# RWKV-7 inverse on TensorE: only the kept half of each level's columns is computed and merged

**Trace summary.** How to read it: one execution, slowest core, us unless ns; L and a number is a source line. 1 busy time by engine, 2 the same in 40 slices (tenths; PEclk the granted TensorE clock), 3 DMA queues, 4 the chain that set the end, 5 groups by cost and what they waited for, 6 DMA issues and landing times. The chain is left out here.

```text
span 3248.6 us, 65770 instructions
## 1 busy us (share of the span) xinstructions
PE 3002.5 (92%) x27928; PEld 2401.2 (74%) x27928; DVE 1790.9 (55%) x3385; ACT 1271.8 (39%) x2314; POOL 63.4 (2%) x36
## 2 busy tenths in 40 slices
PE   8897999999998999999899999888889899999998
PEld 6665767776676777776677877788888887778776
DVE  3555565623366345566554655556666665453465
ACT  4344343321144355555544444322222225443224
POOL 0000000000000010011000000000000000000000
PEclk9998999999999999999999999999999999999999
DMA  3000111242234614222333323431212225431114
GB/s 115 20 20 18 35 33 48 71 155 73 64 116 140 194 41 99 67 74 74 81 81 110 113 102 136 154 133 36 75 36 91 74 77 198 135 116 52 33 58 150
DMA packets 143973, 284.23 MB, mean 87 GB/s; under 512 B 43313, under 2 KB 84289, under 8 KB 142145
## 3 DMA queue, kind: packets, MB, share of 16 engines
q1 hardware_dynamic: 143680, 280.04, 27.3%
HBM read 222.79 MB, written 57.21 MB: 86 GB/s over the span
## 5 line engine op out<-in xcount | busy, mean ns | idle before, releaser
L215 PE MATMUL ps<-xs,wparts 128*128 128x512 f32 (+1 forms) x1664 | 694.4, 417 | 10.7 <-DVE xs L1421 9.6
L217 PE MATMUL ps<-xs,wparts 128*128 128x512 f32 (+1 forms) x1664 | 653.1, 393 | 0.0
L216 PE MATMUL ps<-xs,wparts 128*128 128x512 f32 (+1 forms) x1664 | 652.4, 392 | 0.0
L283 DVE TENSOR_TENSOR wparts<-wring,wparts 128x1024 fp32r<-128x1024 f32 x248 | 304.0, 1226 | 322.2 <-ACT wparts L275 298.5
L215 PEld LDWEIGHTS ps<-xs,wparts 128*128 128x128 f32 (+1 forms) x1664 | 312.7, 188 | 125.8 <-issue 62.5
L275 ACT ACTIVATE wparts<-wring 128x1024 fp32r<-128x1024 f32 x248 | 262.9, 1060 | 277.4 <-PE ps L217 214.6
L217 PEld LDWEIGHTS ps<-xs,wparts 128*128 128x128 f32 (+1 forms) x1664 | 312.4, 188 | 71.0
L216 PEld LDWEIGHTS ps<-xs,wparts 128*128 128x128 f32 (+1 forms) x1664 | 313.5, 188 | 60.3 <-issue 4.5
L2201 ACT ACTIVATE Pm<-Pm,ml 128x128 f32<-128x128 f32 (+1 forms) x384 | 167.9, 439 | 153.9 <-DVE ml L2269 153.8
L2269 DVE CUSTOM_DVE_ANT_0 Pm<-ps,mask 128x128 f32<-128x128 f32 (+1 forms) x384 | 110.9, 349 | 166.6 <-PE ps L2104 166.4
L2577 ACT ACTIVATE M<-ps 128x256 f32<-128x256 f32 x160 | 61.5, 384 | 255.4 <-PE ps L2376 246.5
(11 more groups left out here) (399 smaller groups left out, 5362.9 us busy)
## 6 DMA issues: line engine op xcount, KB each, us to landing
wring<-in_wo SPq DMA_DIRECT2D x96, 512.0 KB, 3.6
ops<-rw SPq DMA_DIRECT2D x32, 640.0 KB, 5.8
wring<-in_w SPq DMA_DIRECT2D x39, 512.0 KB, 3.5
wring<-in_w2u SPq DMA_DIRECT2D x33, 512.0 KB, 4.2
wring<-in_wg SPq DMA_DIRECT2D x24, 512.0 KB, 3.8
wring<-in_w2v SPq DMA_DIRECT2D x24, 512.0 KB, 4.1
wring<-in_w2a SPq DMA_DIRECT2D x24, 512.0 KB, 5.7
MB<-wst SPq DMA_DIRECT2D x48, 256.0 KB, 5.1
```

Of the source, the lines that this page charges most:

```text
L215: nc.tensor.matmul(out, a, c, start=start, stop=False)
L216: nc.tensor.matmul(out, b, c, start=False, stop=False)
L217: return nc.tensor.matmul(out, a, d, start=False, stop=stop)
L283: K.nc.vector.tensor_tensor(W.part(i, 1), W.raw(i), W.part(i, 0).bitcast(F32), ALU.subtract).then_inc(*K.dve.done("w_lo", W.first + i))
```

**Timings so far.**

- time, median of 3 runs: 3256.51 us (3255.3 to 3262.45)
- profiled execution, its time and its span: 3249.92 us, 3248.6 us
- PE busy / weight loads / DVE / ACT over the span: 92% / 74% / 55% / 39%
- granted TensorE clock over the span: 0.976
- 2115 to 2655 us (chains and stages woven): PE busy / DVE busy: 474 of 540 us / 352 of 540 us
- all instructions of `tiles` (L2376) on the chain that ended last: 11% of the span
- matmul instructions of the inverse's levels: ps<-XX,mb / ps<-XX,M / ps<-M,XX: 2560 / 2560 / 2048

**Computes.**

```python
def step(state, inp):
    r_t, w_t, k_t, v_t, av_t, bv_t = inp
    sa = jnp.einsum('bhvk,bhk->bhv', state, av_t)
    state = (state * w_t[:, :, None, :] + sa[..., None] * bv_t[:, :, None, :]
             + v_t[..., None] * k_t[:, :, None, :])
    return state, jnp.einsum('bhvk,bhk->bhv', state, r_t)

xs = tuple(t.astype(jnp.float32).transpose(1, 0, 2, 3)
           for t in (r_h, w_h, k_h, v_h, -kk, kk * a_h))
_, y = lax.scan(step, s0, xs)     # 1024 tokens, 16 heads of 64
```

**Patch.** At level l only half of the columns of each product are kept by the merge: the right block of each pair of blocks for XT, the left one for X. The new code computes only these. `halves` takes every second block of 2^l columns of the moving operand (64 columns become 32, in runs of 2^l), so the results lie packed in the bank: 128 columns for `m1_mm`, 256 for `xt_mm`. ScalarE writes the packed M1 back into every second block of M1, whose other blocks hold zero from a memset at the start. `both_halves` is one strided view on the kept blocks of XT and X, into which one copy_predicated merges 256 elements of each partition where it was 512; the masks are packed likewise, so the constant loaded and converted to bytes grows from 768 to 1344 columns. At level 5 `corner` multiplies only the 32x32 corners that aren't zero or aren't dropped, and the merge takes 128 elements where it was 256. The number of matmul instructions stays.

```diff
--- before.py
+++ after.py
@@ -2354,11 +2354,12 @@
     B.MB, B.MK = sb("mb_", [128, 2, 2, 4, 2, 64]), sb("mk_", [128, 2, 2, 4, 2, 64])
     B.XX, B.M1 = sb("XX", [128, 2, 2, 2, 4, 64]), sb("M1", [128, 2, 4, 64])
     B.Kn, B.Vn, B.Bn = [sb(n, [128, 2, 2, 4, 64]) for n in ("Kn", "Vn", "Bn")]
-    B.cols, B.lm64, B.c2 = sb("cols3", [128, 96]), sb("lm64", [128, 6, 2, 64], U8), sb("c2", [128, 320])
+    B.cols, B.lm64, B.c2 = sb("cols3", [128, 96]), sb("lm64", [128, 1344], U8), sb("c2", [128, 320])
     B.ST, B.zu, B.ys = sb("ST", [128, 2, 2, 64]), sb("zu", [128, 2, 3, 64]), sb("ys", [128, 2, 32])
     B.fin = sb("fin", [128, 2, 1024])
     B.Y2, B.bg = sb("Y", [128, 2, 2, 16, 64]), sb("bg", [128, 2, 2048])
-    B.wide = B.fin[:, 0, 0:768]
+    B.wide = B.fin[:, :, :].rearrange("p s t -> p (s t)")[:, 0:1344]
+    B.half = [None] + [B.lm64[:, 64 + 256 * l:320 + 256 * l] for l in range(5)]
     B.mAR, B.stack = B.c2[:, 0:128], B.c2[:, 256:320]
     B.lnw, B.lnb = B.cols[:, 48:56], B.cols[:, 56:64]
     return B
@@ -2374,6 +2375,16 @@
 
     for rr in RH:
         a = nc.tensor.matmul(out[rr], lhs[rr], rhs[rr], start=start, stop=stop, skip_group_check=True)
+    return a
+
+
+def corner(nc, out, lhs, rhs, lower):
+
+
+    for rr in (0, 64):
+        i, o = rr + 32 * lower, rr + 32 - 32 * lower
+        a = nc.tensor.matmul(out[o:o + 32], lhs[i:i + 32], rhs[i:i + 32], start=True, stop=True,
+                             tile_position=(i, o), skip_group_check=True)
     return a
 
 
@@ -2402,7 +2413,7 @@
     for s in range(2):
         yield from ops_load(K, A, B, s, 0)
     nc.sync.dma_start(B.c2[:, :], A["c2c"][:, 0:320]).then_inc(*sp.done("c2c", by=16))
-    nc.sync.dma_start(B.wide, A["lm"][:, 896:1664]).then_inc(*sp.done("lm_load", 1, by=16))
+    nc.sync.dma_start(B.wide, A["lm"][:, 896:2240]).then_inc(*sp.done("lm_load", 1, by=16))
     nc.sync.dma_start(B.cols[:, :], A["c2"]).then_inc(*sp.done("c2", 1, by=16))
     for n in range(1, ND):
         for s in range(2):
@@ -2441,6 +2452,17 @@
     j, g = divmod(n, 4)
     K.nc.sync.dma_start(B.ops[:, s, n % ND, :], A["rw"][2 * j + s][:, half(g, 1280)]).then_inc(
         *K.sp.done("ops_load", s, n, slot=2 * (n % ND) + s, by=16))
+def halves(x, l, right):
+
+    return x.rearrange("p (n x b) -> p n x b", x=2, b=1 << l)[:, :, right, :]
+
+
+def both_halves(XX, l):
+
+    b, x = 1 << l, XX.rearrange("p x c s -> p (x c s)")
+    return x[:, b:512 - b].rearrange("p (x k b) -> p x k b", x=2, b=b)[:, :, ::2, :]
+
+
 
 
 
@@ -2482,16 +2504,21 @@
         pe.wait_ge(*(yield "xt", s, n, l - 1))
         pe.wait_ge(*(yield old))
         for c in range(4):
-            a = tiles(nc, bank[:, half(c, 64)], LT[:, c, :], X[:, c, :])
+            if l < 5:
+                a = tiles(nc, bank[:, half(c, 32)], LT[:, c, :], halves(X[:, c, :], l, 0))
+            else:
+                a = corner(nc, bank[:, half(c, 32)], LT[:, c, 32:64], X[:, c, 0:32], 0)
         a.then_inc(*pe.done("m1_mm", s, n, l))
         yield STEP
         bank, old = B.RG.take(("xt_mm", s, n, l), ("xt", s, n, l))
         pe.wait_ge(*(yield "m1", s, n, l))
         pe.wait_ge(*(yield old))
         for c in range(4):
-            a = tiles(nc, bank[:, half(c, 64)], M1[:, c, :], XT[:, c, :])
-            if l < 5:
-                a = tiles(nc, bank[:, 256 + 64 * c:320 + 64 * c], XT[:, c, :], M1[:, c, :])
+            if l == 5:
+                a = corner(nc, bank[:, half(c, 32)], M1[:, c, 0:32], XT[:, c, 32:64], 1)
+            else:
+                tiles(nc, bank[:, half(c, 32)], M1[:, c, :], halves(XT[:, c, :], l, 1))
+                a = tiles(nc, bank[:, 128 + 32 * c:160 + 32 * c], XT[:, c, :], halves(M1[:, c, :], l, 0))
         a.then_inc(*pe.done("xt_mm", s, n, l))
         yield STEP
 
@@ -2583,7 +2610,10 @@
     yield STEP
     for l in range(1, 6):
         act.wait_ge(*(yield "m1_mm", s, n, l))
-        copied(B.M1[:, s], K.bank["m1_mm", s, n, l], "m1", s, n, l)
+        act.in_order()
+        nc.scalar.activation(halves(B.M1[:, s].rearrange("p c x -> p (c x)"), l, 0),
+                             K.bank["m1_mm", s, n, l][:, 0:128].rearrange("p (n b) -> p n b", b=1 << l),
+                             ACT.Copy).then_inc(*act.done("m1", s, n, l))
         if l < 4:
             if n >= 2:
                 act.wait_ge(*(yield "y_mm", s, n - 2, 3))
@@ -2660,7 +2690,7 @@
     dve.in_order()
     nc.vector.tensor_copy(XX[:, 0], B.stack.unsqueeze(1).to_broadcast([128, 4, 64])).then_inc(*dve.done("xt_eye", s, n))
     dve.in_order()
-    nc.vector.copy_predicated(XX[:, 0], B.lm64[:, 0, 0, :].unsqueeze(1).to_broadcast([128, 4, 64]),
+    nc.vector.copy_predicated(XX[:, 0], B.lm64[:, 0:64].unsqueeze(1).to_broadcast([128, 4, 64]),
                               B.MB[:, s, b, :, 0, :]).then_inc(*dve.done("xt", s, n, 0))
     yield STEP
     dve.wait_ge(*(yield "mk_mm", s, n))
@@ -2671,12 +2701,14 @@
     yield STEP
     for l in range(1, 6):
         yield STEP
-        kinds = 2 if l < 5 else 1
         dve.wait_ge(*(yield "xt_mm", s, n, l))
+        w, src, mask = 256 if l < 5 else 128, K.bank["xt_mm", s, n, l], B.half[l]
         dve.in_order()
-        nc.vector.copy_predicated(
-            XX[:, 0:kinds], B.lm64[:, l, 0:kinds, :].unsqueeze(2).to_broadcast([128, kinds, 4, 64]),
-            K.bank["xt_mm", s, n, l][:, 0:256 * kinds].rearrange("p (x c s) -> p x c s", x=kinds, c=4)).then_inc(
+        if l < 5:
+            dst, view = both_halves(XX, l), lambda x: x.rearrange("p (x n b) -> p x n b", x=2, b=1 << l)
+        else:
+            dst, view = XX[:, 0, :, 32:64], lambda x: x.rearrange("p (c b) -> p c b", b=32)
+        nc.vector.copy_predicated(dst, view(mask[:, 0:w]), view(src[:, 0:w])).then_inc(
             *dve.done("xt", s, n, l))
         yield STEP
 
@@ -2760,7 +2792,8 @@
     nc, dve = K.nc, K.dve
     dve.wait_ge(*(yield "lm_load", 1))
     dve.in_order()
-    nc.vector.tensor_copy(B.lm64[:, :, :, :].rearrange("p l x t -> p (l x t)"), B.wide[:, :]).then_inc(*dve.done("lm", 1))
+    nc.vector.memset(B.M1[:, :, :, :], 0.0).then_inc(*dve.done("lm", 2))
+    nc.vector.tensor_copy(B.lm64[:, :], B.wide).then_inc(*dve.done("lm", 1))
     dve.wait_ge(*(yield "c2c"))
     yield from weave(*[stage_dve(K, B, s, 0) for s in range(2)], steps=True)
 
@@ -3424,7 +3457,7 @@
             mixA, h = K.sb(s1, "mixA", [128, 8, 2, 1024], F32R), K.sb(s1, "h", [128, 8, 1024])
             o2 = o2_layout(K, A, s1, h, mixA)
             o2.stat, o2.ss3, o2.rw = K.sb(s1, "stat", [128, 8, 8]), K.sb(s1, "ss3", [128, 8, 2]), rw
-            K.sb(s1, "gap", [128, 256])
+            K.sb(s1, "gap", [128, 400])
             rw.W = o2.W = Weights(K, s1, late_units(A), LATE_W0, 3)
             with ExitStack() as s2:
                 rw.mixB = o2.mixB = K.sb(s2, "mixB", [128, 8, 2, 1024], F32R)
@@ -3502,7 +3535,11 @@
     for l in range(7):
         B=1<<l
         lm[:,l]=((s//(2*B)==t//(2*B))&(s//B%2==0)&(t//B%2==1))
-    A["lm"]=np.concatenate([lm.reshape(128,-1)]+[x for l in range(6) for x in (lm[i%64,l,:64],lm[:64,l,:].T[i%64,:64])],1)
+    L=[lm.reshape(128,-1),lm[i%64,0,:64]]
+    for l in range(1,6):
+        right=(np.arange(64)>>l)%2==1
+        L+=[np.tile(lm[i%64,l,:64][:,right],(1,4)),np.tile(lm[:64,l,:64].T[i%64][:,~right],(1,4))]
+    A["lm"]=np.concatenate(L,1)
     return A
```

**Outcome.** New time over old: 0.9966, so close to no change.

| | before | after |
|---|---|---|
| median, us | 3254.59 (20 runs) | 3241.28 (20 runs, 3236.31 to 3256.24) |
| ratio to before | | 0.9966, 95% interval 0.9957 to 0.9975 |
| profiled execution: time, span, us | 3249.92, 3248.6 | 3245.77, 3244.5 |
| granted TensorE clock, profiled execution | 0.976 | 0.970 |
| DVE busy over the span, us | 1790.9 | 1758.0 |

The change is faster by 0.34% of 3254.59 us, 11 us; the two medians differ by 13 us. The forecast was 3226 us with a range of 3188 to 3250: the time lies inside the range, but the gain is less than half of the forecast one.

The account below looks back on a forecast made before the run. The prediction took TensorE, busy 474 of 540 us in the recurrence stretch, to set the pace; 22 us from TensorE plus 10 from shorter waits minus 2 gave 30 us saved, 3226 us, range 3188 to 3250.

Parts of the forecast that it names:

- TensorE's term: Inverse's levels in the recurrence stretch: halved moving columns save 2 to 5 ns on 7168 matmul instructions, 14 to 36 us, say 22.
- the 16 ns that streaming alone would give: Matmul interval at 32 moving columns by the slope from 128 and 64; would save TensorE 86 us, not expected.
- the 92 ns of a burst of four instructions: Interval of full 128x128 weight loads with 64 moving columns, (0.55 - 0.275) / 3, used to estimate the 64x64 load.
- Its quarter: A 64x64 weight load, a quarter of the array by halves of rows and columns, estimated at 23 to 27 ns.
- a little more: Level 5, loading 32x32 weights, was to save slightly more per matmul than the 2 to 5 ns; no separate size.
- VectorE's term: Merges shorten by 37 us plus some 4 us; a quarter, 10 us, counted as shorter TensorE waits for short copies.
- The way to slower: Short runs of 2 to 16 elements slow merges to, say, 1.4 us; about 3295 us; slower overall given 0.08.
- Half of 85 us: Exposed half of the work VectorE would gain if merges took 1.4 us instead of 0.44; kernel about 3295 us.
- The 2 us for the larger constant: At the start, a larger constant, its conversion and a memset were to cost about 2 us.

**Why the forecast was half right.**

**Main cause.** The kernel became 11 us faster (0.9966 of before, where 30 us were forecast), and that gain comes from the shorter merges on VectorE and the new buffer addresses, not from TensorE's narrower products. With only the merges halved, all products being full, it was 13 us faster (0.9960, 0.9947 to 0.9973); 4 of these us (0.9987) are the new addresses of later buffers alone, and 9, give or take 5, the shorter merges. Halving the moving columns of 6144 matmul instructions, the larger part of the change, gave nothing back: with the full columns put in again and all else kept, the kernel was at 0.9952, no slower than with the halved ones. As differences between these kernels the parts are: layout -4, merges -9, the 32x32 corners about -3 to -5, the halved columns about +5 to +6 (4.6 and 6.5 us in two pairs of kernels), together about -11. That they add up is no check, as each is a difference between neighbours on the same way from the old kernel to the new; single terms have an interval of some 4 to 5 us.

**TensorE's term was the step that failed.** The prediction took 2 to 5 ns off each of 7168 matmul instructions, 22 us in all, from an estimate that a 64x64 weight load takes 23 to 27 ns beside the 28 ns of 64 moving columns. The order of the argument was right (it rejected the 16 ns that streaming alone would give), the size was not. Instructions with 64x64 weights start every 27.5 ns with 16 and with 32 moving columns and every 28.5 ns with 64, so the load was already nearly as long as the stream: 1 ns saved, some 6 us on 6144 instructions, and the lower clock below took more than that. The rows for this were there: 106 ns from start to start for a full load with 2 columns, by four, is 26.5 ns with nothing added, which leaves 2 ns at most. The estimate leaned on the 92 ns of a burst of four instructions, too short a burst to divide. Its quarter was also right for another reason than the one given: the prediction halved for rows and again for columns, but weights of 32 rows and of 64 rows took 29 and 27.5 ns. The columns make one half; the other goes with the two tiles that take turns, each of which starts one only every 55 to 57 ns.

**Level 5.** The prediction gave it "a little more" than the others. The 32x32 corners were the only products that got clearly faster, from 27.5 to 16 ns for the first product and from 29 to 20 ns for the second, 1024 instructions, some 10 us of TensorE. Only 3 to 5 us of these reached the time. Some of the rest shows in two places: the weight load of the next product now waits for ScalarE's copy of M1 behind the shorter burst (6.5 us of such waits with corners and full columns, 0.5 us with the merges alone), and the clock was lower (0.970 to 0.974 over six runs with the corners, 0.975 to 0.978 over five without). How it divides between these was not settled. The wait, in the kernel with the corners and full columns:

```profile
PEld ps L2386 <- ACT M L2623: 6.5, 18, 1.0
```

**The clock was missing from the sum.** Two kernels with equal merges and equal counts of matmul instructions, one with 64 and one with 32 moving columns, had a granted clock of 0.975 to 0.978 (5 runs) and 0.966 to 0.973 (12 runs) of 2.4 GHz, and the second was 6.5 us slower (0.9980 against 0.9960), though its intervals and its ScalarE copies were shorter. In the profiles TensorE was at the lower level, 1.2 GHz, for 84 us of the recurrence stretch with halved columns and corners and for 85 us with halved columns alone, for 60 us with full columns and corners, and for 26 to 40 us in three kernels with full products (26 with the merges alone, 32 in the kernel before, 40 in the kernel before at the new addresses). The stretch in each (length, busy us of PE, PEld, DVE, ACT, POOL, clock), in the order before, merges alone, full columns with corners, halved columns without corners:

```profile
2086.90:2654.50 567.60, 499.12 (x14720) 479.46 (x14720) 363.15 (x883) 149.26 (x352) 0.00 (x0) 0.97 0.22 75
2084.60:2646.50 561.90, 493.82 (x14720) 476.09 (x14720) 330.38 (x884) 149.26 (x353) 0.00 (x0) 0.98 0.22 77
2087.70:2651.00 563.30, 495.29 (x14720) 476.60 (x14720) 330.29 (x884) 145.54 (x352) 0.00 (x0) 0.95 0.22 76
2085.30:2658.50 573.20, 512.45 (x14720) 498.90 (x14720) 330.27 (x884) 132.48 (x352) 0.00 (x0) 0.93 0.22 75
```

Time at the lower level costs: among 20 runs of the full change the two with a clock of 0.963 and 0.964 took 3256 and 3255 us, the three at 0.971 3239 to 3240 us. Over 86 runs of six kernels, each kernel's runs compared with their own mean, 0.001 less of granted clock went with about 1.5 us more. By that slope, an estimate, the mean clocks of 0.970 and 0.976 of the pair above stand for some 10 us, more than the whole difference of 6.5 us, and the full change, with 0.969 where the kernel before had 0.974 to 0.975 (means of 17 and 15 of its runs beside the variants, as those beside the full change have no clock on record), lost some 9 us in this way: most of what is missing from the forecast once TensorE's saving is put right. Which part of the narrower products lowers the clock (fewer columns, the short runs in which they are read, other values in M1) was not separated. The Trainium skill's page "TensorE: Matmul & The Clock Gate", section "What's actually happening", says that the throttled state is the default and that activity releases it; the runs here don't show what releases it, only which of two kernels was granted less.

**VectorE's term held in size, not in its reason.** The prediction counted a quarter of 41 us of saved merges, 10 us, as shorter waits of TensorE for short copies, such as the copy of u, that queue behind the merges. Saved were 33 us, since the merges of level 1, with blocks of two elements, kept their 0.73 us (the others went to 0.43), and about 9 us of it reached the time. But TensorE's 18 waits for the copy of u were 22.6 us before and 21.5 us with only the merges halved, and its idle time in the recurrence stretch was 68.5 and 68.1 us. In 15 of the 18 waits the copy had queued behind VectorE's work at the opening of a stage and the normalization of outputs, which the change leaves as they are; only in three, 3.5 us in all, did two merges stand ahead of it too, and these three became 1 us shorter. What does get shorter is the wait of the weight loads for the merges themselves, 10.0 to 5.3 us; and the mean granted clock was 0.002 higher with the merges alone than in the kernel before, an estimated 3 us by the slope above. So that the 9 us met the 10 is in part luck. With every merge issued twice 108 us more work cost 73 us and TensorE's wait for the merges grew from 6.2 to 56.7 us, so longer merges do come onto TensorE's path, for a larger share than shorter ones leave it.

**The way to slower** that the prediction named, short runs making a merge 1.4 us long, did not come true: two-element runs took 0.73 us, 1.7 times what four-element runs take for the same 256 elements and no more than the full merge took. (Half of 85 us on top of 3256.5 us is also 3299 us and not 3295.) The 2 us for the larger constant were not seen: the stretch began between 2084.6 and 2089.3 us in all kernels, with no order between old and new.

**Not in the prediction:** the 4 us of the layout (0.9987, 0.9978 to 0.9996). Its cause is open.

**What to carry to other kernels.**

Before cutting the moving columns of small matmuls, compare the columns of the weights: here the interval went by the larger of the two counts, so cut both (64x32 weights with 32 moving columns took 16 ns, each cut alone left 27.5 to 29 ns). Where the load already binds, fewer moving columns save next to nothing, and here the granted clock took back more than that; the cheaper evacuation needs no narrower product and can be had alone. Before counting on shorter waits, look at what the other engine does during such a wait: here it did work that the change left as it was. Compare the granted clock of many runs of each kernel, and make a variant with only the memory layout of a change, when the gain is some tenths of a per cent.

**What was not expected of the hardware.**

- Halving the columns that move, with the same count of instructions at nearly the same interval, went with a granted clock of 0.966-0.973 over whole runs, where it was 0.975-0.978.
- With 32 moving columns, weights of 64x64 and of 32x64 took nearly the same interval (27.5 and 29 ns), and weights of 64x32 took 16 ns.
- A predicated copy of 256 elements from PSUM took 0.73 us with blocks of two elements and 0.43 us with blocks of four or more.
- The same part of the program took 594.1 us in both profiles with the old buffer addresses and 584.8 to 588.2 us in the five with addresses 576 bytes further on.
- Matmul instructions with 32 weight columns and 32 moving columns started 16 ns apart on average, on two tiles in turn. The Trainium skill's page "TensorE: Matmul & The Clock Gate", section "Wait — 56ns, not 53.3ns?", says that start to start never drops below about 25 ns. Over both tiles together this case does, and the measurement decides; each tile by itself started one every 32 ns.
